# ALiBi bias tables added in PSUM by identity matmuls, in the attention of a hybrid decoder layer on eight cores

## The chip, the cores and the metric

The kernel runs on all eight cores of one Trainium2 chip (two dies of four cores). Each core has a matrix engine (PE; its weight loads are shown apart as PEld), a vector engine (DVE), a scalar engine (ACT), a general engine (POOL) and a queue engine (SP). The metric is the device time in microseconds of the slowest core. The cores share nothing in the work: each computes half of one sequence, with no exchange.

## The reference, cut to what matters

One decoder layer: a SwiGLU feed-forward block, a combined projection to q, k, v and u, a dilated sliding-window attention with ALiBi beside a state-space mixer, an output projection, and a second feed-forward block. Batch 4, sequence 8192, width 1024, 8 heads of 64. The part that the change touches is this one:

```
DILATED_BRANCHES = ((128, 1), (512, 4), (2048, 16))   # window, dilation
s = einsum('bhqe,bhke->bhqk', q, k) * 64 ** -0.5
steps = BLOCK + qi - ci                 # query 0..127 against 256 keys
bias = -slope[h] * steps * dilation
s = where(0 <= steps <= n_back and key_pos >= 0, s + bias, -inf)
p = exp(s - m);  o = p @ v / sum(p)     # branches merged by their denominators
```

So to every block of 128 queries by 256 keys a bias is added before the exponential. It depends on the head and the branch alone, and at the start of the sequence the older 128 keys are masked out.

## The kernel before, in words

The kernel runs in phases, with a barrier of all engines after each: `f1` (first feed-forward), `ip` (projection, with the generation of state-space weights mixed in), `at` (attention), `s2` (state-space mixer), `op` (output projection), `f2` (second feed-forward). Each engine has one list of instructions in program order. `P.op` adds one and names the buffers that it reads and writes, from which the semaphore waits follow; nothing reorders the lists.

In the attention phase every core works on 4096 queries. The outer loop is over four pairs of heads (`hp`). A pair loads qT, kT and vT (head dimension on the partitions, 64 for each head of the pair). Then, for each of three branches with dilation d of 1, 4 and 16:

- 48 blocks of vT are transposed on PE (L562, PSUM tile `att`) and copied into `vtok` by ACT and DVE.
- 64 blocks follow, 32 for each head of the pair. `stage_a` of a block multiplies two 128-key tiles of kT (64 partitions, the stationary operand) with a 128-query tile of qT (64 partitions, every d-th column) into PSUM tile `ats` (L590). DVE adds the bias table and writes f32 to SBUF tile `atsb` (L601; at the first block of a run in two pieces, L594 and L597). ACT takes the exponential into the bf16 tile `atpT` (L604). `stage_b` multiplies `atpT` with `vtok`, 128 partitions, twice into PSUM tile `ato` (L614), and DVE copies or adds that into `acc` in SBUF (L619, L623).
- `stage_b` of a block is issued two blocks behind its `stage_a`, so PE's list alternates: two score matmuls of block i, two output matmuls of block i-2. There are three `ats`, three `atsb`, three `atpT` and two `ato` buffers.

The weights of every matmul are loaded anew. After three branches DVE divides by the denominators in eight steps (L633 to L639), about 64 us with hardly any PE work. In all there are 4 x 3 x 64 = 768 blocks. The loads of the bias tables (`atab`, `btab`, f32) are issued first on SP's queue, and q, k and v stand behind them (L540 to L551). The identity matrix comes through POOL's queue, which converts f32 to bf16 on the way (L539).

Of the kernel before, what the change touches and what calls it, by code (L numbers as in the profile page):

```python
# [7 lines left out]
F32 = mybir.dt.float32  # L8
BF16 = mybir.dt.bfloat16
AF = mybir.ActivationFunctionType  # L10
# [225 lines left out]
def build(debug=None):  # L236
# [12 lines left out]
    atab_d = dt_("atab", [128, 24 * 256], F32, kind="ExternalInput").ap()  # L249
    btab_d = dt_("btab", [128, 24 * 128], F32, kind="ExternalInput").ap()  # L250
# [18 lines left out]
    with ExitStack() as gstack:  # L269
# [247 lines left out]
        def attn_phase():  # L517
            name = "at"
            KW = SEQ - 2048
            with ExitStack() as st:  # L520
                def S(nm, shape, dt):
                    return st.enter_context(nc.sbuf_tensor(name + nm, shape, dt))
                ident = S("ident", [128, 128], BF16)
                atab = S("atab", [128, 24, 2, 128], F32)
                btab = S("btab", [128, 24, 128], F32)
# [5 lines left out]
                sb = [S("sb%d" % i, [128, 2, 128], F32) for i in range(3)]  # L531
# [8 lines left out]
                P.op("sp", lambda e: e.dma_start(out=atab[:], in_=atab_d.rearrange("p (a b c) -> p a b c", a=24, b=2)), w=["atab"], dma=("at", "c1"))  # L540
                P.op("sp", lambda e: e.dma_start(out=btab[:], in_=btab_d.rearrange("p (a c) -> p a c", a=24)), w=["btab"], dma=("at", "c2"))
# [4 lines left out]
                for hp in range(4):  # L546
# [6 lines left out]
                    for br, d in enumerate((1, 4, 16)):  # L553
# [28 lines left out]
                        def stage_a(idx, h2, r_, n_, d=d, br=br, hp=hp, nblk=nblk, n0=n0):  # L582
                            rows = slice(h2 * 64, h2 * 64 + 64)
                            tix = (hp * 2 + h2) * 3 + br
                            kb = r_ + d * 128 * (n_ - 1)
                            qb = r_ + d * 128 * n_ - 2048
                            sbi = idx % 3
                            for hh in range(2):
                                k0 = kb + hh * 128 * d
                                P.op("pe", (lambda e, hh=hh, k0=k0: e.matmul(  # L590
                                    psS[sbi][:, hh, :], lhsT=kT[rows, k0:k0 + 127 * d + 1:d], rhs=qT[rows, qb:qb + 127 * d + 1:d],
                                    start=True, stop=True)), r=["kT", "qT"], w=[("psS", sbi)])
                            if n_ == n0:
                                P.op("dve", (lambda e: e.tensor_tensor(  # L594
                                    out=sb[sbi][:, 0, :], in0=psS[sbi][:, 0, :], in1=btab[:, tix, :], op=ALU.add)),
                                    r=[("psS", sbi), "btab"], w=[("sb", sbi)])
                                P.op("dve", (lambda e: e.tensor_tensor(  # L597
                                    out=sb[sbi][:, 1, :], in0=psS[sbi][:, 1, :], in1=atab[:, tix, 1, :], op=ALU.add)),
                                    r=[("psS", sbi), "atab"], w=[("sb", sbi)])
                            else:  # L600
                                P.op("dve", (lambda e: e.tensor_tensor(  # L601
                                    out=sb[sbi][:], in0=psS[sbi][:, 0:2, :], in1=atab[:, tix, :, :], op=ALU.add)),
                                    r=[("psS", sbi), "atab"], w=[("sb", sbi)])
                            P.op("act", (lambda e: e.activation(out=pT[sbi][:], in_=sb[sbi][:], func=AF.Exp, scale=0.125)),  # L604
                                 r=[("sb", sbi)], w=[("pT", sbi)])
# [651 lines left out]
def make_inputs(inputs):  # L1257
# [21 lines left out]
    btab_first = np.full((128, 24, 128), -240000.0, np.float32)  # L1279
    btab_second = np.ascontiguousarray(atab[:, :, 0, :])  # L1280
# [69 lines left out]
```

How the kernel before makes its waits and increments, by code:

```python
        def emit(eng_name, e):  # L186
            for o in streams[eng_name]:
                for d in o.waits:
                    if d.is_dma:
                        e.wait_ge(d.sem, d.val)
                    else:
                        assert d.count is not None
                        e.wait_ge(esem[d.eng], d.count)
                ins = o.fn(e)
                if o.is_nop:
                    continue
                if o.is_dma:
                    ins.then_inc(o.sem, 16)
                elif o.signaled:
                    ins.then_inc(esem[eng_name], 1)
```

## Time and profile before

| | us |
|---|---|
| median of 2 runs | 5885.8 (5882.21 and 5889.39) |
| profiled execution | 5768.0 |
| its span on the slowest core, core 0 | 5766.5 |
| spans of all cores | 5727.0 to 5766.5 |
| attention phase in it, first table load to the store of the last pair | about 2571 to 3612 |

The times in the traces are counted from the span's start. The durations are those of the profiled execution, which is 2% below the median of the runs. The clock that is granted to PE is shown as a share of full speed: 1.00 is 2.4 GHz, 0.50 is 1.2 GHz. Busy matmuls overlap each other, so the busy share of PE says little by itself; the starts say more.

### The profile page before, as it was taken

The page shows a single profiled execution, that of the slowest core. Times are in us where ns is not written, and L with a number is a line of the kernel's source. Part 1 is how long each engine was busy: PE and PEld are TensorE (multiplying, and loading weights), DVE is VectorE, ACT ScalarE, POOL GpSimd, SP SyncE. Part 2 cuts the span into 40 slices and gives each one's busy share as a digit, 9 for nine tenths or more (in the row PEclk, how much of TensorE's full clock was granted, in tenths as well). Part 3 has the DMA queues.
Part 4 walks back from the last instruction along what each step waited for, and adds up shares of the span by engine and source line. Part 5 has one row for each costly group of instructions (what it writes and reads, how often), then busy time and mean ns, then how long its engine had stood idle before and what let it go on. Part 6 is the DMA issues. An engine that isn't in the chain of part 4 may idle for free. (4 is left out here: it accounts for less than half of the span.)

```text
span 5766.5 us, 68678 instructions; the slowest of 8 cores (5727.0 to 5766.5 us)
## 1 busy us (share of the span) xinstructions
PE 4565.6 (79%) x20965; PEld 2023.1 (35%) x21312; DVE 2922.3 (51%) x5326; ACT 1459.6 (25%) x2533; POOL 69.2 (1%) x64
## 2 busy tenths in 40 slices
PE   6999999998999938778484755286695548999997
PEld 2444444443444413333132322132231213444443
DVE  2444444444444425427878888767762332333332
ACT  1222222221222101115242332154352211221121
POOL 0000000000000000000000000000000000000000
PEclk9999999999999969885555555698897778999998
DMA  9112111122121143240000000100003428212112
GB/s 150 37 52 51 37 45 37 52 62 70 52 58 53 37 94 117 67 156 1 37 1 37 30 8 1 51 15 15 15 1 95 146 99 146 59 44 73 44 44 59
DMA packets 189122, 324.60 MB, mean 56 GB/s; under 512 B 5856, under 2 KB 96864, under 8 KB 185696
## 3 DMA queue, kind: packets, MB, share of 16 engines
q0 software_dynamic: 53616, 96.01, 9.9%
q1 hardware_dynamic: 97200, 173.85, 9.0%
q10 hardware_dynamic: 37952, 50.33, 2.5%
q8 instruction: 184, 3.01, 0.2%
q14 instruction: 170, 1.39, 0.1%
HBM read 265.19 MB, written 100.66 MB: 63 GB/s over the span
## 5 line engine op out<-in xcount | busy, mean ns | idle before, releaser
L424 PE MATMUL f1pG<-f1hT,f1win 128*128 128x512 bf16 x2770 | 674.3, 385 | 23.4 <-DMA f1win<-ffn_w_in 18.0
L428 PE MATMUL f1pU<-f1hT,f1win 128*128 128x512 bf16 x2756 | 662.5, 380 | 14.7 <-DVE f1act L433 11.4
L444 PE MATMUL f1pY<-f1act,f1wout 128*128 128x512 bf16 x2756 | 623.4, 380 | 6.5 <-DMA f1wout<-ffn_w_out 3.4
L433 DVE TENSOR_TENSOR f1act<-f1sg,f1pU 128x512 bf16<-128x512 bf16 x352 | 240.2, 682 | 701.7 <-PE f1pU L428 590.8
L431 ACT ACTIVATE f1sg<-f1pG 128x512 bf16<-128x512 f32 x352 | 210.1, 597 | 935.8 <-PE f1pG L424 837.5
L492 PE MATMUL ipp<-iph,ipw 128*128 128x512 bf16 x1503 | 344.3, 385 | 74.3 <-DMA ipw<-w_mix_in 69.5
L424 PEld LDWEIGHTS f1pG<-f1hT,f1win 128*128 128x128 bf16 x2816 | 277.8, 99 | 355.1 <-issue 34.5
L428 PEld LDWEIGHTS f1pU<-f1hT,f1win 128*128 128x128 bf16 x2816 | 276.1, 98 | 349.6 <-issue 22.7
L604 ACT ACTIVATE atpT<-atsb 128x256 bf16<-128x256 f32 x768 | 317.4, 416 | 312.0 <-PE ats L590 136.0
L444 PEld LDWEIGHTS f1pY<-f1act,f1wout 128*128 128x128 bf16 x2816 | 275.7, 98 | 337.0 <-issue 5.8
L590 PE MATMUL ats<-atqT,atkT 64*128 64x128 bf16 x1536 | 368.5, 337 | 0.0
L433 DVE TENSOR_TENSOR f2act<-f2sg,f2pU 128x512 bf16<-128x512 bf16 x176 | 120.5, 684 | 451.3 <-PE f2pU L428 407.3
L424 PE MATMUL f2pG<-f2hT,f2win 128*128 128x512 bf16 x1380 | 333.3, 382 | 15.4 <-DMA f2win<-ffn_w_in 13.7
L614 PE MATMUL ato<-atpT,atvtok 128*128 128x128 bf16 x1536 | 294.1, 295 | 59.2 <-ACT atpT L604 19.2
L428 PE MATMUL f2pU<-f2hT,f2win 128*128 128x512 bf16 x1380 | 330.6, 380 | 1.6 <-issue 0.2
L444 PE MATMUL f2pY<-f2act,f2wout 128*128 128x512 bf16 x1379 | 310.8, 379 | 1.4
L562 PE MATMUL att<-atident,atvT 128*128 128x128 bf16 x576 | 74.1, 309 | 270.1 <-ACT atvtok L569 200.2
L1060 ACT ACTIVATE s2Hs<-s2a 128x512 bf16<-128x512 f32 x352 | 208.6, 597 | 293.8 <-PE s2a L1102 183.3
L1062 DVE CAST s2Hs<-s2a 128x512 bf16<-128x512 f32 x352 | 240.7, 690 | 62.2 <-PE s2a L1123 42.0
L601 DVE TENSOR_TENSOR atsb<-ats,atatab 128x256 f32<-128x256 f32 x600 | 253.1, 423 | 13.8 <-PE ato L614 2.2
L492 PEld LDWEIGHTS ipp<-iph,ipw 128*128 128x128 bf16 x1536 | 151.7, 99 | 248.2 <-issue 82.8
L331 DVE TENSOR_TENSOR f1sq<-f1ysb 128x512 bf16<-128x512 f32 x256 | 169.9, 685 | 135.6 <-ACT f1ysb L448 103.7
(184 smaller groups left out, 4990.6 us busy)
## 6 DMA issues: line engine op xcount, KB each, us to landing
f1xa<-xT SPq DMA_DIRECT2D x16, 2048.0 KB, 9.4
f1ysb<-xT POOLq DMA_DIRECT2D x16, 2048.0 KB, 15.3
h2T<-f1h2c SPq DMA_DIRECT2D x128, 128.0 KB, 1.7
x1T<-f1ysb SPq DMA_DIRECT2D x8, 2048.0 KB, 6.5
iph<-h2T SPq DMA_DIRECT2D x16, 1024.0 KB, 6.8
qkvuT<-ipstg ACTq DMA_DIRECT2D x8, 2048.0 KB, 12.7
opx<-x1T SPq DMA_DIRECT2D x8, 2048.0 KB, 8.9
x2T<-opx ACTq DMA_DIRECT2D x8, 2048.0 KB, 6.6
```

The lines of the kernel that those rows point to most:

```text
L424: P.op("pe", (lambda e, c=c, f=f, pb=pb: e.matmul(pG[pb][:], lhsT=win[:, c, f * 128:(f + 1) * 128], rhs=hT[:, c, :], start=(c == 0), stop= ...
L428: P.op("pe", (lambda e, c=c, f=f, pb=pb: e.matmul(pU[pb][:], lhsT=win[:, c, DFF + f * 128:DFF + (f + 1) * 128], rhs=hT[:, c, :], start=(c ...
L431: P.op("act", (lambda e, pb=pb: e.activation(out=sg[pb][:], in_=pG[pb][:], func=AF.Silu)), r=[("pG", pb)], w=[("sg", pb)])
L433: P.op("dve", (lambda e, pb=pb, f=f: e.tensor_tensor(out=act[:, f, :], in0=sg[pb][:], in1=pU[pb][:], op=ALU.mult)), r=[("sg", pb), ("pU", ...
L444: P.op("pe", (lambda e, j=j, f=f, pb=pb: e.matmul(pY[pb][:], lhsT=wout[:, f, j * 128:(j + 1) * 128], rhs=act[:, f, :], start=(f == 0), sto ...
L492: P.op("pe", (lambda e, k=k, cc=cc, pb=pb, slot=slot: e.matmul(pp[pb][:], lhsT=wmi[:, k, cc * 128:(cc + 1) * 128], rhs=hin[slot][:, k, :], ...
L590: P.op("pe", (lambda e, hh=hh, k0=k0: e.matmul(psS[sbi][:, hh, :], lhsT=kT[rows, k0:k0 + 127 * d + 1:d], rhs=qT[rows, qb:qb + 127 * d + 1: ...
L601: P.op("dve", (lambda e: e.tensor_tensor(out=sb[sbi][:], in0=psS[sbi][:, 0:2, :], in1=atab[:, tix, :, :], op=ALU.add)), r=[("psS", sbi), " ...
L604: P.op("act", (lambda e: e.activation(out=pT[sbi][:], in_=sb[sbi][:], func=AF.Exp, scale=0.125)), r=[("sb", sbi)], w=[("pT", sbi)])
L614: P.op("pe", (lambda e, hh=hh, vb=vb: e.matmul(psO[ob][:, 0:128], lhsT=vtok[:, vb, h2, :], rhs=pT[sbi][:, hh, :], start=(hh == 0), stop=(h ...
L1060: P.op("act", (lambda e: e.activation(out=dst, in_=psA[pb][:], func=AF.Copy)), r=[("psA", pb)], w=keys_w)
L1062: P.op("dve", (lambda e: e.tensor_copy(out=dst, in_=psA[pb][:])), r=[("psA", pb)], w=keys_w)
```

## The change

The bias tables are no longer added by DVE. On the host each f32 table is split into a bf16 part and a bf16 remainder (`hilo`). After each score matmul, PE adds both parts into the same PSUM tile by two matmuls whose stationary operand is the 128 x 128 identity. ACT then reads PSUM directly. The f32 tile `sb` and the DVE additions are gone. The tables in DRAM are twice as large and are loaded through POOL's converting queue, behind the identity, instead of SP's.

```
-                atab = S("atab", [128, 24, 2, 128], F32)
-                btab = S("btab", [128, 24, 128], F32)
+                atab = S("atab", [128, 2, 24, 2, 128], BF16)
+                btab = S("btab", [128, 2, 24, 128], BF16)
-                P.op("sp", lambda e: e.dma_start(out=atab[:], in_=atab_d...), w=["atab"], dma=("at", "c1"))
-                P.op("sp", lambda e: e.dma_start(out=btab[:], in_=btab_d...), w=["btab"], dma=("at", "c2"))
+                P.op("pool", lambda e: e.dma_start(out=atab[:], in_=atab_d...), w=["atab"], dma=("at", "c1"))
+                P.op("pool", lambda e: e.dma_start(out=btab[:], in_=btab_d...), w=["btab"], dma=("at", "c2"))
...
                             for hh in range(2):
                                 k0 = kb + hh * 128 * d
                                 P.op("pe", (lambda e, hh=hh, k0=k0: e.matmul(
                                     psS[sbi][:, hh, :], lhsT=kT[rows, ...], rhs=qT[rows, ...],
-                                    start=True, stop=True)), r=["kT", "qT"], w=[("psS", sbi)])
-                            (DVE tensor_tensor add of btab / atab, psS -> sb, one or two instructions)
-                            P.op("act", ... activation(out=pT[sbi][:], in_=sb[sbi][:], func=AF.Exp, scale=0.125))
+                                    start=True, stop=False)), r=["kT", "qT"], w=[("psS", sbi)])
+                                for hl in range(2):
+                                    if n_ == n0 and hh == 0:
+                                        tb_ = btab[:, hl, tix, :]
+                                    else:
+                                        tb_ = atab[:, hl, tix, hh, :]
+                                    P.op("pe", (lambda e, hh=hh, tb_=tb_, hl=hl: e.matmul(
+                                        psS[sbi][:, hh, :], lhsT=ident[:], rhs=tb_, start=False, stop=(hl == 1))),
+                                        r=["atab", "btab", "ident"], w=[("psS", sbi)])
+                            P.op("act", ... activation(out=pT[sbi][:], in_=psS[sbi][:, 0:2, :], func=AF.Exp, scale=0.125))
```

PE's list in the middle of the first loop of blocks, with d = 1, before (`ats` are scores from q and k, `ato` outputs, and the digit is the buffer):

```order
L614 MATMUL ato1<-atpT0,atvtok 128x128 [waits sem_act,sem_dve]
L614 MATMUL ato1<-atpT0,atvtok 128x128
L590 MATMUL ats0<-atqT,atkT 128x128 x2
L614 MATMUL ato0<-atpT1,atvtok 128x128 [waits sem_act,sem_dve]
L614 MATMUL ato0<-atpT1,atvtok 128x128
L590 MATMUL ats1<-atqT,atkT 128x128 x2
```

The same place in the changed kernel:

```order
L589 MATMUL ats0<-atqT,atkT 128x128
L597 MATMUL ats0<-atatab,atident 128x128 x2
L589 MATMUL ats0<-atqT,atkT 128x128
L597 MATMUL ats0<-atatab,atident 128x128 x2
L610 MATMUL ato1<-atpT1,atvtok 128x128 [waits sem_act,sem_dve]
L610 MATMUL ato1<-atpT1,atvtok 128x128
L589 MATMUL ats1<-atqT,atkT 128x128
L597 MATMUL ats1<-atatab,atident 128x128 x2
```

A block has eight matmuls instead of four, and each of its two score matmuls (64 partitions) now stands between matmuls of 128 partitions. The waits ahead of the output matmuls are as before.

POOL's list at the start of the phase, in the changed kernel:

```order
L538 DMA atident<-ident 128x128
L539 DMA atatab<-atab 128x12288
L540 DMA atbtab<-btab 128x6144
L541 MEMSET atvtok 128x48x64
L542 MEMSET atvtok 128x48x64 [waits sem_pool]
```

The two table loads moved here from the head of SP's list, and SP's list of the phase begins with qT.

The first bias matmuls on PE, after the first transposes, in the changed kernel:

```order
L561 MATMUL att1<-atident,atvT 128x128 x3
L589 MATMUL ats0<-atqT,atkT 128x128 [waits dsem_38,dsem_37]
L597 MATMUL ats0<-atbtab,atident 128x128 [waits dsem_35,dsem_36]
L597 MATMUL ats0<-atbtab,atident 128x128
L589 MATMUL ats0<-atqT,atkT 128x128
```

The waits on dsem_35 and dsem_36 are those on the two table loads, and they now stand in PE's list, once.

## Rows read from the trace of the kernel before

**Rows 1.** The page: span, busy time by engine, granted clock in 40 slices.
```profile
span 5766.5 us, 68678 instructions; the slowest of 8 cores (5727.0 to 5766.5 us)
PE 4565.6 (79%) x20965; PEld 2023.1 (35%) x21312; DVE 2922.3 (51%) x5326; ACT 1459.6 (25%) x2533; POOL 69.2 (1%) x64
PEclk9999999999999969885555555698897778999998
```
**Rows 2.** Windows over the twelve block loops: length, busy us (count) by engine, clock.
```profile
2605.20:2654.00 48.80, 42.40 (x256) 16.82 (x256) 41.76 (x131) 26.69 (x66) 0.00 (x0) 0.50 0.01 2
2662.40:2712.90 50.50, 43.37 (x259) 17.98 (x257) 45.07 (x137) 26.88 (x66) 0.00 (x0) 0.50 0.01 2
2721.60:2782.70 61.10, 59.27 (x257) 21.90 (x256) 49.16 (x161) 26.96 (x66) 0.00 (x0) 0.50 0.02 5
...
sum 639.30, PE 580.04 PEld 227.13 DVE 544.46 ACT 322.25 POOL 0.00; mean PE 48.34 PEld 18.93 DVE 45.37 ACT 26.85 POOL 0.00
```
**Rows 3.** Lines of the attention phase: busy us, mean ns, idle before and releasers.
```profile
L604 ACT ACTIVATE atpT<-atsb 128x256 bf16<-128x256 f32 x768 | 317.4, 416 | 312.0 <-PE ats L590 136.0 <-DVE atsb L601 67.5 <-DVE atacc L619 53.1
L601 DVE TENSOR_TENSOR atsb<-ats,atatab 128x256 f32<-128x256 f32 x600 | 253.1, 423 | 13.8 <-PE ato L614 2.2 <-PE ats L590 2.0 <-ACT atpT L604 1.3
L623 DVE TENSOR_TENSOR atacc<-atacc,ato 128x128 f32<-128x128 f32 x512 | 190.6, 372 | 21.1 <-PE ato L614 12.2 <-DVE atsb L601 2.9 <-PE ats L590 1.3
L619 DVE COPY atacc<-ato 128x128 f32<-128x128 f32 x256 | 72.9, 285 | 17.5 <-PE ato L614 10.5 <-PE ats L590 1.2
```
**Rows 4.** Timeline, loop of d = 1: start, length, engine and line.
```profile
2615.15 0.39 PE L590 MATMUL ats<-atqT,atkT 64*128 64x128 bf16 x2
...
2615.50 0.37 PE L614 MATMUL ato<-atpT,atvtok 128*128 128x128 bf16 x2
...
2615.80 0.13 PEld L590 LDWEIGHTS ats<-atqT,atkT 64*128 64x128 bf16 x2 [0.20 <-issue]
2615.80 0.39 PE L590 MATMUL ats<-atqT,atkT 64*128 64x128 bf16 x2
...
2616.46 0.28 PE L590 MATMUL ats<-atqT,atkT 64*128 64x128 bf16 x1
```
**Rows 5.** Timeline, loop of d = 4, PE.
```profile
2925.02 0.40 PE L590 MATMUL ats<-atqT,atkT 64*128 64x128 bf16 x2
...
2925.68 0.40 PE L590 MATMUL ats<-atqT,atkT 64*128 64x128 bf16 x2
```
**Rows 6.** Timeline, loop of d = 16, PE.
```profile
3000.45 0.39 PE L614 MATMUL ato<-atpT,atvtok 128*128 128x128 bf16 x2
...
3000.77 0.67 PE L590 MATMUL ats<-atqT,atkT 64*128 64x128 bf16 x2
...
3001.38 0.39 PE L614 MATMUL ato<-atpT,atvtok 128*128 128x128 bf16 x2
```
**Rows 7.** The tile ato: one matmul's duration, min/median/max ns.
```profile
L614 PE MATMUL ato<-atpT,atvtok x1536: 262/301/315, 2607.2 to 3543.2; 128*128 128x128 bf16 x192
```
**Rows 8.** Timeline, PE, from the last transposes to the first scores.
```profile
2604.22 1.01 PE L562 MATMUL att<-atident,atvT 128*128 128x128 bf16 x8 [0.47 <-ACT atvtok L569]
2605.16 0.71 PE L590 MATMUL ats<-atqT,atkT 64*128 64x128 bf16 x5
```
**Rows 9.** Windows of ten microseconds: two in the block loops, one in f1.
```profile
2730.00:2740.00 10.00, 9.60 (x43) 3.39 (x41) 7.96 (x27) 4.17 (x10) 0.00 (x0) 0.50 0.01 2
2870.00:2880.00 10.00, 9.30 (x56) 3.67 (x56) 9.16 (x28) 5.82 (x14) 0.00 (x0) 0.50 0.01 2
140.00:150.00 10.00, 9.95 (x46) 4.48 (x46) 3.79 (x6) 1.19 (x2) 0.00 (x0) 0.98 0.01 2
```
**Rows 10.** The page's group for f1's gate matmuls: busy us, mean ns of one.
```profile
L424 PE MATMUL f1pG<-f1hT,f1win 128*128 128x512 bf16 x2770 | 674.3, 385 | 23.4 <-DMA f1win<-ffn_w_in 18.0
```
**Rows 11.** Windows over the first loads, and over s2's converting loads (last column GB/s).
```profile
2571.40:2595.50 24.10, 0.00 (x0) 0.02 (x1) 0.00 (x0) 0.00 (x0) 5.90 (x3) 0.50 0.92 371
3630.00:3640.00 10.00, 5.80 (x16) 2.15 (x17) 8.43 (x32) 1.88 (x2) 0.00 (x0) 0.55 1.01 216
```
**Rows 12.** DMA issues: KB each, us to landing.
```profile
s2selT<-selT POOLq DMA_DIRECT2D x1, 2048.0 KB, 26.2
atatab<-atab SPq DMA_DIRECT2D x1, 3072.0 KB, 10.0
atbtab<-btab SPq DMA_DIRECT2D x1, 1536.0 KB, 13.4
```

More of the change, by code:

```diff
@@ L248, in build @@
     ident_d = dt_("ident", [128, 128], F32, kind="ExternalInput").ap()
-    atab_d = dt_("atab", [128, 24 * 256], F32, kind="ExternalInput").ap()
-    btab_d = dt_("btab", [128, 24 * 128], F32, kind="ExternalInput").ap()
+    atab_d = dt_("atab", [128, 2 * 24 * 256], F32, kind="ExternalInput").ap()
+    btab_d = dt_("btab", [128, 2 * 24 * 128], F32, kind="ExternalInput").ap()
     x1T = dt_("x1T", [D, HALF], F32, kind=dbg_kind).ap()
@@ L530, in attn_phase @@
                 acc = S("acc", [128, 2, HALF], F32)
-                sb = [S("sb%d" % i, [128, 2, 128], F32) for i in range(3)]
                 pT = [S("pT%d" % i, [128, 2, 128], BF16) for i in range(3)]
@@ L539, in attn_phase @@
                 P.op("pool", lambda e: e.dma_start(out=ident[:], in_=ident_d), w=["ident"], dma=("at", "c"))
-                P.op("sp", lambda e: e.dma_start(out=atab[:], in_=atab_d.rearrange("p (a b c) -> p a b c", a=24, b=2)), w=["atab"], dma=("at", "c1"))
-                P.op("sp", lambda e: e.dma_start(out=btab[:], in_=btab_d.rearrange("p (a c) -> p a c", a=24)), w=["btab"], dma=("at", "c2"))
+                P.op("pool", lambda e: e.dma_start(out=atab[:], in_=atab_d.rearrange("p (h a b c) -> p h a b c", h=2, a=24, b=2)), w=["atab"], dma=("at", "c1"))
+                P.op("pool", lambda e: e.dma_start(out=btab[:], in_=btab_d.rearrange("p (h a c) -> p h a c", h=2, a=24)), w=["btab"], dma=("at", "c2"))
                 P.op("pool", lambda e: e.memset(vtok[:, :, 0, 64:128], 1.0), w=["vones"])
@@ L591, in stage_a @@
                                     psS[sbi][:, hh, :], lhsT=kT[rows, k0:k0 + 127 * d + 1:d], rhs=qT[rows, qb:qb + 127 * d + 1:d],
-                                    start=True, stop=True)), r=["kT", "qT"], w=[("psS", sbi)])
[L593 to L605, printed above, removed]
+                                    start=True, stop=False)), r=["kT", "qT"], w=[("psS", sbi)])
[7 more added lines that the diff above has]
+                                        r=["atab", "btab", "ident"], w=[("psS", sbi)])
+                            P.op("act", (lambda e: e.activation(out=pT[sbi][:], in_=psS[sbi][:, 0:2, :], func=AF.Exp, scale=0.125)),
+                                 r=[("psS", sbi)], w=[("pT", sbi)])
                         def stage_b(idx, h2, r_, n_, d=d, br=br, hp=hp, nblk=nblk, n0=n0):
@@ L1278, in make_inputs, with hilo @@
                 atab[:, h * 3 + br, hh, :] = np.where(valid, -slopes[h] * d * steps * 8.0, -240000.0)
-    btab_first = np.full((128, 24, 128), -240000.0, np.float32)
-    btab_second = np.ascontiguousarray(atab[:, :, 0, :])
+    def hilo(t):
+        hi = t.astype(ml_dtypes.bfloat16).astype(np.float32)
+        lo = (t - hi).astype(ml_dtypes.bfloat16).astype(np.float32)
+        return np.ascontiguousarray(np.stack([hi, lo], axis=1))
+    btab_first = hilo(np.full((128, 24, 128), -240000.0, np.float32))
+    btab_second = hilo(np.ascontiguousarray(atab[:, :, 0, :]))
+    atab = hilo(atab)
     common["w_mix_in"] = np.ascontiguousarray(inputs["w_mix_in"][0], dtype=np.float32)
```

## The prediction, made before the changed kernel ran

> **What bounds the kernel now.** I read the page first. The change touches the attention phase alone, and there the granted clock is 0.5 in every slice [rows 1]. Then the windows over the twelve block loops: they take 639.3 us, 0.832 us for each of 768 blocks, and neither engine is idle long: DVE is busy 544 us, PE 580 us [rows 2]. The lines show what DVE does for a block: 423 ns of bias addition and 285 or 372 ns of accumulation [rows 3]. That looks like a kernel bound by DVE, with half of DVE's work about to go. The timeline says something else. In the loop of d = 1 the score matmuls of neighbouring blocks start at 2615.15, 2615.80 and 2616.46, every 0.655 us [rows 4]; with d = 4 it is 0.66 us [rows 5]; with d = 16 the outputs start at 3000.45 and 3001.38, every 0.93 us [rows 6]. What fills these periods on PE? A single output matmul lasts 0.26 to 0.315 us [rows 7], and eight transposes without a wait between them last 1.01 us, so they start every (1.01 - 0.31) / 7 = 0.10 us; five score matmuls in a row also start every (0.71 - 0.31) / 4 = 0.10 us [rows 8]. Four matmuls are thus 0.40 us of 0.655. The rest is two pauses of 0.1275 us. They stand where PE goes from matmuls of 128 partitions to those of 64, and back. The last output matmul before 2615.80 began at 2615.50 + 0.37 - 0.31 = 2615.56, and the weight load of the next score matmul starts only 0.24 us later, with PEld idle for 0.20 us and no semaphore named ("issue") [rows 4]. The same gap stands where nothing but the number of partitions changes and no data is late: the last of the eight transposes began at 2604.22 + 1.01 - 0.31 = 2604.92, and the first score matmul at 2605.16 [rows 8]. So the steady period is PE's, by count of matmuls and of such changes, and DVE adds hiccups to it: the real mean is 0.76 us for d = 1, 0.79 for d = 4 and 0.955 for d = 16 (loop lengths over 64) [rows 2].
>
> **The change part by part.**
> *DVE's additions go.* 600 long ones and 168 pairs leave DVE, and it keeps 285 to 372 ns for each block [rows 3]. This removes the hiccups: at most the distance from the real means to the steady periods, (0.832 - (0.655 + 0.66 + 0.93) / 3) x 768 = 64 us.
> *ACT reads PSUM.* The exponential takes 416 ns from SBUF [rows 3]. From PSUM it may be shorter or longer by some tens of ns. Hidden in either case under a block of over 1.3 us.
> *PE gets four matmuls for each block,* 3072 in all, each with its weight load. At the clock of this phase that is 4 x 0.10 = 0.40 us. The list goes q, I, I, q, I, I, V, V (q of 64 partitions; I and V of 128). Before, a block had two changes of the number of partitions; now there are four. By the row that is nearest, the same change in the same phase, each costs 0.1275 us. So the addition is 0.40 + 0.255 = 0.655 us, exactly what a block of d = 1 takes now. Bounds for one new pause: nothing, and 0.1275 us.
> *Strided queries.* The 0.275 us by which d = 16 is longer than d = 1 comes with its score matmuls (0.67 us for two against 0.39) [rows 4, 6]. They are as many as before, so it stays.
> New periods: 1.31, 1.32 and 0.93 + 0.655 = 1.585 us. Nothing hides them, since PE is then the engine that never waits: ACT needs 0.42 and DVE 0.37 us for a block. Output matmuls still wait for an exponential that was released a block and more earlier. Loops: 256 x (1.31 + 1.32 + 1.585) = 1079 us against 639.3, **+440 us**. The removed hiccups are inside this figure.
> *Waits in PE's list.* The two semaphore waits ahead of the outputs are the same as before, but they now follow a matmul of 128 partitions, without a pause that could cover them. In the worst case they cost what one matmul pitch does, 0.10 us: 77 us in all. I take nothing, as PE has a backlog at that point, and keep 77 for the range.
> *The table loads.* SP's queue is freed for q, k and v, and POOL's gets 3072 + 1536 KB to write. Loads that convert move 216 GB/s at best in this trace, plain ones 371 [rows 11]. So 4.7 MB at 216 is 22 us, and q, k and v (1024 + 1536 + 1536 KB, 4.2 MB) at 371 are 11 us: 33 us from 2572, or 2605. The first bias matmul stands behind transposes that now end at about 2605 [rows 8]. Since vT lands no later than now, I take +2 us. Bounds: -5, and +20, if the tables behave like the slower 26.2 us for a second load of 2048 KB [rows 12]. This happens once.
> *The clock.* For the sum I keep 0.50. In the block loops PE was busy for 9.3 and 9.6 of 10 us and the clock stayed at 0.50 [rows 9]. The share of time in which the array takes in columns is also nearly what it was: 0.80 of 1.31 us after, 0.40 of 0.655 before.
> Transposes, divisions, stores and all other phases are as they were. **Sum: 5768.0 + 440 + 2 = 6210 us** for an execution like the profiled one (+7.7%). The runs shown have their median 118 us above it; nothing in the attention phase would make that distance shrink, so I carry it over: 5885.8 + 442 = **6328 us**.
>
> **A rule on the pauses.** The rows show a gap of 0.24 us at each change between 128 and 64 partitions; they show it only between tiles of different purpose (transposes, scores, outputs) and never between a score and an identity matmul. The Trainium skill (TensorEngine Tiling (Array Packing), Key Properties) says that changing the tiling mode drains the TensorE. It counts a contraction of 64 as a mode of its own. By this rule every change pays, four in a block: the sum above. Without it the gaps could belong to the hand-over between stages, two in a block as now: the first rival.
>
> **The rivals.**
> *1. Only the hand-over pauses.* The new changes inside a block cost nothing. Period 0.655 + 0.40 = 1.055, 1.06 and 1.33 us: loops 882 us, +243, so 6013, or **6131** by the runs. For it: no row has the new pair of neighbours. Against it: transposes to scores, a quite different hand-over, has the same 0.24 us [rows 8]. Chance 0.07.
> *2. The clock rises (not slower).* PE has nothing left to wait for in these loops, and in f1, where it streams without a pause, the clock is 0.98 [rows 9]. There a matmul of 512 columns starts every 9.95 / 46 = 0.216 us, so one of 128 takes 0.055. What lies behind the stream hardly shrinks: 385 ns less 216 is 169 at full clock [rows 10], 310 less 100 is 210 at half [rows 7]. So a pause would be 0.1275 x 0.8 = 0.10 us, between 0.064 and 0.1275. Period 8 x 0.055 + 4 x 0.10 = 0.84 us, and 1.115 with d = 16: loops 715 us, +78 with the tables, 5846 or **5964** by the runs, +1.3%. With all at its best (pause 0.064, strided reads twice as fast) the loops are 573 us, -64; with all at its worst 800, +163. It turns faster than now where a pause is under 0.075 us. For it: no wait of PE is left. Against it: PE busy 96% at 0.50 [rows 9], the pauses themselves, and twelve starts from half clock, since transposes with waits or long divisions stand ahead of each loop. Chance 0.12.
> The Trainium skill (TensorE: Matmul & The Clock Gate, "Why this matters for your kernels") says to keep TensorE continuously busy to get past its throttled state. By that rule alone this rival would be the forecast; the two rows at 0.50 with PE hardly ever idle do not agree with it.
> *3. No pause anywhere and full clock.* PE needs 0.44 us for a block, ACT 0.42. Loops 256 x (0.45 x 2 + 0.715) = 413 us, -224: 5544, or **5662** by the runs. It needs the gaps now seen to come from something that the identity matmuls fill. Against it: the gap with "issue" and no releaser. Chance 0.03.
> Something else slower: 0.02.
>
> **How the numbers follow.** The forecast has the remaining 0.76, and the predicted time is its own: 6328 us. The range reaches down to rival 1, 6131, rounded to 6125, which also takes in the forecast without the 118 us (6210). It reaches up to 6328 + 77 + 20 = 6425, rounded to 6420. Left out are rivals 2 and 3 and a little beyond the top: under 0.2. About 2% is what a measurement of this kernel can tell from no change. Slower by over 2%: forecast, rival 1, the unnamed rest and the worse part of rival 2, 0.76 + 0.07 + 0.02 + 0.03 = 0.88. Within 2%: most of rival 2, 0.08. Faster: rival 3 and a sliver of rival 2, 0.04.
>
> **What would show it.** In the changed profile the block loops of d = 1 should have scores that start every 0.65 us, in pairs to a block of 1.31 us; a gap of some 0.2 us between a score matmul and the identity matmul behind it, with "issue" and no semaphore; DVE and ACT waiting for PE nearly all the time; a clock of 0.50 from 2600 on; and phases behind the attention shifted by about 440 us, not changed. The prediction fails if the clock in the loops reads 1.00, if identity matmuls start 0.10 us after a score matmul, or if PE waits for ACT or DVE.

## The result, and the profile after

The changed kernel is slower: the ratio of its time to that of the kernel before is 1.0796, 95% interval 1.0771 to 1.082. All its runs have their median at 6424.45 us (11 runs), those of the kernel before at 5885.8 us (now 10 runs). The ratio compares only executions in which no die had a lower granted clock than the other; some runs of both kernels had one, which is why the medians lie above the profiled executions (6243.2 and 5768.0 us). The prediction was 442 us on 5768.0, a ratio of 1.077, and 6328 us for the median, between 6125 and 6420.

The head of the changed kernel's page answers to [rows 1]:

```profile
span 6241.7 us, 71938 instructions; the slowest of 8 cores (6202.6 to 6241.7 us)
PE 5105.4 (82%) x24384; PEld 2348.5 (38%) x24384; DVE 2648.7 (42%) x4390; ACT 1436.8 (23%) x2533; POOL 70.3 (1%) x66
PEclk8999999999999699755555555569889777999998
```

DVE is relieved by 274 us and PE's busy time rises by 540. The stretch at clock 0.5 (the digit 5 in the row PEclk) grew from seven slices of 144 us to nine of 156 us. The windows over the block loops (core 4, the slowest here; columns as in [rows 2]) show where:

```profile
2628.97:2713.15 84.18, 83.78 (x515) 43.85 (x515) 18.82 (x65) 24.97 (x66) 0.00 (x0) 0.50 0.01 1
2721.46:2806.65 85.19, 84.69 (x515) 44.73 (x515) 24.94 (x65) 24.91 (x66) 0.00 (x0) 0.50 0.01 1
2815.12:2917.85 102.73, 102.25 (x513) 48.83 (x512) 24.02 (x65) 24.92 (x66) 0.00 (x0) 0.50 0.01 2
...
sum 1088.13, PE 1082.60 PEld 549.40 DVE 270.96 ACT 299.19 POOL 0.00; mean PE 90.22 PEld 45.78 DVE 22.58 ACT 24.93 POOL 0.00
```

The loops take 1088 us instead of 639: +449 (+447 where the windows of the kernel before are cut in the same way, which gives 641.0). Each of the four loops of a kind has nearly the same length, and the clock is 0.50 throughout. Lines of the page, with mean ns and what ended the idle time, show who waits now (to be read against [rows 3]):

```profile
L597 PE MATMUL ats<-atatab,atident 128*128 128x128 bf16 x2736 | 541.6, 302 | 0.0
L600 ACT ACTIVATE atpT<-ats 128x256 bf16<-128x256 f32 x768 | 294.4, 383 | 781.0 <-PE ats L597 767.8
L619 DVE TENSOR_TENSOR atacc<-atacc,ato 128x128 f32<-128x128 f32 x512 | 195.4, 382 | 555.8 <-PE ato L610 554.7
L610 PE MATMUL ato<-atpT,atvtok 128*128 128x128 bf16 x1536 | 319.9, 313 | 5.5 <-DVE atacc L619 3.9
L589 PEld LDWEIGHTS ats<-atqT,atkT 64*128 64x128 bf16 x1536 | 181.4, 118 | 300.8 <-issue 300.8
```

ACT spends nearly all of its idle time in the loops waiting for PE, and so does DVE; PE waits for no one but itself: the weight loads of the score matmuls stand still for 300.8 us in all, 0.196 us each, with the releaser "issue". One block of d = 1 on the timeline (start, length, engine and line), against [rows 4]:

```profile
2640.31 0.29 PE L589 MATMUL ats<-atqT,atkT 64*128 64x128 bf16 x1
...
2640.53 0.40 PE L597 MATMUL ats<-atatab,atident 128*128 128x128 bf16 x2
...
2640.85 0.10 PEld L589 LDWEIGHTS ats<-atqT,atkT 64*128 64x128 bf16 x1 [0.20 <-issue]
2640.86 0.29 PE L589 MATMUL ats<-atqT,atkT 64*128 64x128 bf16 x1
...
2641.07 0.40 PE L597 MATMUL ats<-atatab,atident 128*128 128x128 bf16 x2
...
2641.26 0.42 PE L610 MATMUL ato<-atpT,atvtok 128*128 128x128 bf16 x2
2641.61 0.10 PEld L589 LDWEIGHTS ats<-atqT,atkT 64*128 64x128 bf16 x1 [0.20 <-issue]
2641.61 0.29 PE L589 MATMUL ats<-atqT,atkT 64*128 64x128 bf16 x1
```

From 2640.31 to 2641.61 a block takes 1.30 us. From a single score matmul to the identity matmul behind it PE takes 0.22 us (2640.31 to 2640.53, 2640.86 to 2641.07), although matmuls of one kind start every 0.10 us [rows 8]. From a pair of identity matmuls to the next score it takes 0.33 us. But identity and output matmuls, all of 128 partitions, follow each other without a gap: the identity pair starts at 2641.07 and the output pair at 2641.26.

Outside the loops one thing in the attention phase moved: the first wait of PE for vT. These are the waits of the kernel before (core 0), then of the changed one (core 4): total, times, longest.

```profile
PE att L562 <- DMA atvT<-qkvuT: 69.8, 4, 35.4
```
```profile
PE att L561 <- DMA atvT<-qkvuT: 82.5, 4, 47.6
```

Core by core the longest wait rose from between 35.3 and 37.1 us to between 43.0 and 47.6, by 7 to 12 us on each of the eight. The phase from its first load on SP's queue to its last store takes 3611.94 - 2571.38 = 1040.6 us before and 4082.69 - 2584.58 = 1498.1 after, +457.5. The loops give 447 to 449 of that and the wait for vT 12, both to within the few us by which such windows can be cut differently. The other 18 us between the profiled executions (475 in all) lie outside the attention, 13 of them ahead of it, where the instructions are the same. On core 0 the attention of the changed kernel begins at 2558.22, 13 us earlier than in the kernel before and not later, so these 18 us differ with the core and the execution that is read.

### The profile page after: what moved, and what is told of

Read it like the earlier page. It is cut to its first block and busy times, and to the rows that moved or that the text cites. A ratio compares the mean times of both kernels' runs of the same rounds, so it can differ in the third digit from the quotient of the medians.

```text
span 6241.7 us, 71938 instructions; the slowest of 8 cores (6202.6 to 6241.7 us)
## 1 busy us (share of the span) xinstructions
PE 5105.4 (82%) x24384; PEld 2348.5 (38%) x24384; DVE 2648.7 (42%) x4390; ACT 1436.8 (23%) x2533; POOL 70.3 (1%) x66
## 5 line engine op out<-in xcount | busy, mean ns | idle before, releaser
L428 PE MATMUL f1pU<-f1hT,f1win 128*128 128x512 bf16 x2816 | 680.2, 385 | 11.5 <-DVE f1act L433 11.5
L597 PE MATMUL ats<-atatab,atident 128*128 128x128 bf16 x2736 | 541.6, 302 | 0.0
L589 PE MATMUL ats<-atqT,atkT 64*128 64x128 bf16 x1536 | 516.5, 336 | 0.0
L600 ACT ACTIVATE atpT<-ats 128x256 bf16<-128x256 f32 x768 | 294.4, 383 | 781.0 <-PE ats L597 767.8
L619 DVE TENSOR_TENSOR atacc<-atacc,ato 128x128 f32<-128x128 f32 x512 | 195.4, 382 | 555.8 <-PE ato L610 554.7
L610 PE MATMUL ato<-atpT,atvtok 128*128 128x128 bf16 x1536 | 319.9, 313 | 5.5 <-DVE atacc L619 3.9
L589 PEld LDWEIGHTS ats<-atqT,atkT 64*128 64x128 bf16 x1536 | 181.4, 118 | 300.8 <-issue 300.8
```

The costliest lines, as they stand in the source:

```text
L428: P.op("pe", (lambda e, c=c, f=f, pb=pb: e.matmul(pU[pb][:], lhsT=win[:, c, DFF + f * 128:DFF + (f + 1) * 128], rhs=hT[:, c, :], start=(c ...
L589: P.op("pe", (lambda e, hh=hh, k0=k0: e.matmul(psS[sbi][:, hh, :], lhsT=kT[rows, k0:k0 + 127 * d + 1:d], rhs=qT[rows, qb:qb + 127 * d + 1: ...
L597: P.op("pe", (lambda e, hh=hh, tb_=tb_, hl=hl: e.matmul(psS[sbi][:, hh, :], lhsT=ident[:], rhs=tb_, start=False, stop=(hl == 1))), r=["ata ...
L600: P.op("act", (lambda e: e.activation(out=pT[sbi][:], in_=psS[sbi][:, 0:2, :], func=AF.Exp, scale=0.125)), r=[("psS", sbi)], w=[("pT", sbi)])
L610: P.op("pe", (lambda e, hh=hh, vb=vb: e.matmul(psO[ob][:, 0:128], lhsT=vtok[:, vb, h2, :], rhs=pT[sbi][:, hh, :], start=(hh == 0), stop=(h ...
```

## The experiments

My theory: PE pauses for 0.11 to 0.13 us at half clock whenever the number of partitions over which its matmuls contract changes between 64 and 128, in either direction, and each block of the changed kernel has four such changes instead of two. The rivals: the identity matmuls themselves, or their accumulation into PSUM that was just written, are the cost; or the pause belongs to a hand-over between stages; or the kernel before was bound by DVE.

**e1_grouped.** The order of the matmuls, with the start and stop flags that this order needs.
```
                            for hh in range(2):  (score matmul)
-                               ... start=True, stop=False)
-                               for hl in range(2): (identity matmul of this hh)
+                               ... start=(hh == 0), stop=False)
+                           for hh in range(2):
+                               for hl in range(2): (identity matmul), stop at the last of the four
```


> The changed kernel with the eight matmuls of a block in another order: both score matmuls (64 partitions) first, then the four identity matmuls, then the outputs. Same matmuls, two changes of the number of partitions for a block instead of four. Theory (each change pauses PE by about 0.12 us): the block of d = 1 goes from 1.316 to about 1.08 us, the loops lose 768 x 0.24 = 180 us, and the run is about 3% shorter than the changed kernel, still some 4.5% longer than the kernel before. The clock should stay at 0.50, but this is where it could start to rise, since pauses are only a fifth of the block. Rival (the loss is the four added matmuls and their weight loads, or an accumulation into PSUM that was just written, wherever they stand): the block stays within 0.03 us of 1.316.

Ratio to the kernel before 1.0508 (1.043 to 1.0586). Timeline of PE, d = 1:
```profile
2640.31 0.39 PE L589 MATMUL ats<-atqT,atkT 64*128 64x128 bf16 x2
2640.63 0.61 PE L598 MATMUL ats<-atatab,atident 128*128 128x128 bf16 x4
2641.03 0.42 PE L611 MATMUL ato<-atpT,atvtok 128*128 128x128 bf16 x2
2641.39 0.39 PE L589 MATMUL ats<-atqT,atkT 64*128 64x128 bf16 x2
```
A block takes 1.08 us and the loops 909 us, 180 below the changed kernel. That is the number that was expected. The same eight matmuls are cheaper by 0.23 us if two changes are taken out, so the rival "the matmuls themselves" falls. Two score matmuls in a row start 0.39 - 0.29 = 0.10 us apart, so a matmul of 64 partitions is not slow in itself. The clock stayed at 0.50, with PE busy for 69.25 of the 69.65 us of the first loop.

**e2_high_only.** One identity matmul behind each score instead of two.
```
-                                for hl in range(2):
+                                for hl in range(1):
...
-                                        ... start=False, stop=(hl == 1)))
+                                        ... start=False, stop=True))
```


> The changed kernel with the high bf16 part of the tables alone: one identity matmul behind each score matmul instead of two (the bias loses its remainder). Two matmuls fewer for a block, but still four changes of the number of partitions. Theory: only the pitch of two matmuls goes, 2 x 0.107 us, so the block of d = 1 takes 1.10 us and the loops lose 164 us; the gaps of 0.22 us (score to identity) and 0.247 us (identity to score) stay. Rival (the identity matmuls themselves carry the loss of 0.65 us a block): half of it goes, 0.33 us a block, 250 us in all, and the block takes 0.99 us.

The loops are 925 us, 163 less than in the changed kernel, against 164 expected. PE's timeline:
```profile
2620.39 0.29 PE L589 MATMUL ats<-atqT,atkT 64*128 64x128 bf16 x1
2620.61 0.29 PE L597 MATMUL ats<-atatab,atident 128*128 128x128 bf16 x1
2620.83 0.29 PE L589 MATMUL ats<-atqT,atkT 64*128 64x128 bf16 x1
2621.05 0.29 PE L597 MATMUL ats<-atatab,atident 128*128 128x128 bf16 x1
```
Score and identity alternate every 0.22 us, in both directions. Two matmuls less in each of 768 blocks saved 163 us, 0.106 us each, and the rest of the 0.22 us, about 0.11 us, is what a change costs. No ratio to the kernel before can be given for this run; the spans of its cores in the profiled execution are 6026.0 to 6058.7 us.

**e3_padded.** Keys are held twice, with zeros in the other head's 64 partitions, and the scores contract over 128.
```
-                kT = S("kT", [128, KW], BF16)
+                kT = S("kT", [128, 2, KW], BF16)
+                P.op("pool", lambda e: e.memset(kT[64:128, 0, :], 0.0), w=["vones"])
+                P.op("pool", lambda e: e.memset(kT[0:64, 1, :], 0.0), w=["vones"])
...              (one load of 64 partitions for each head of the pair)
-   lhsT=kT[rows, k0:k0 + 127 * d + 1:d], rhs=qT[rows, qb:qb + 127 * d + 1:d],
+   lhsT=kT[:, h2, k0:k0 + 127 * d + 1:d], rhs=qT[:, qb:qb + 127 * d + 1:d],
```


> The changed kernel with the keys held twice, each head's 64 partitions with zeros in the other 64, so that score matmuls contract over 128 partitions (the same result, the same number of matmuls, no change of the number of partitions anywhere in the loops). Theory: all four pauses go. At half clock the block of d = 1 is 8 x 0.107 = 0.86 us; with no pause left the clock should rise, as in f1, and then the block is bounded by PE's 8 x 0.056 = 0.45 us and ACT's 0.38, with d = 16 some 0.3 us longer for the strided queries. Loops: about 440 us with the clock up (the run about 5550 to 5650 us in an execution like the profiled one, 2 to 4% below the kernel before), about 730 us with the clock at 0.50 (some 1.5% above it). Rival (pauses belong to the hand-over between stages, not to the number of partitions): the block stays near 1.3 us and nothing moves.

Ratio 0.9771 (0.9729 to 0.9813): faster than the kernel before, with the identity matmuls in, though the interval leaves open whether by the full 2%. Windows over the loops:
```profile
2616.95:2648.75 31.80, 31.27 (x518) 29.81 (x517) 18.86 (x65) 24.96 (x66) 0.00 (x0) 0.98 0.01 3
2656.20:2694.35 38.15, 37.72 (x518) 37.37 (x517) 25.20 (x65) 25.13 (x66) 0.00 (x0) 0.96 0.01 3
2702.25:2755.35 53.10, 52.59 (x514) 38.88 (x512) 24.29 (x65) 25.14 (x66) 0.00 (x0) 0.96 0.02 3
...
sum 493.73, PE 487.38 PEld 425.22 DVE 273.35 ACT 300.81 POOL 0.00; mean PE 40.61 PEld 35.44 DVE 22.78 ACT 25.07 POOL 0.00
```
The same 6144 matmuls as in the changed kernel (3072 of them with the identity), 493.7 us instead of 1088, and the clock is 0.95 to 0.98 in the twelve loops. PE's timeline without a gap, at full clock:
```profile
2626.66 0.22 PE L594 MATMUL ats<-atqT,atkT 128*128 128x128 bf16 x1
2626.72 0.27 PE L602 MATMUL ats<-atatab,atident 128*128 128x128 bf16 x2
2626.83 0.22 PE L594 MATMUL ats<-atqT,atkT 128*128 128x128 bf16 x1
2626.89 0.28 PE L602 MATMUL ats<-atatab,atident 128*128 128x128 bf16 x2
```
Scores and identities follow at 0.055 us each. In the loops nothing but the number of partitions of the scores changed; the accumulation and the order are those of the changed kernel. So neither the hand-over between stages nor the accumulation into PSUM that was just written is what pauses PE. The loops were expected at 440 us with the clock up. Most of what is missing is in d = 4 and d = 16: 38.15 us for 64 blocks of d = 4 is 0.60 us each, where 0.45 was expected (see e8). Outside the loops the padding has a price: the longest wait for vT is 48.1 to 53.6 us over the cores, 1 to 8 us more than on the same cores of the changed kernel.

**e4_no_bias.** The identity matmuls are left out and nothing takes their place.
```
-                                for hl in range(2):
-                                    ... (identity matmul)
```


> The changed kernel without any bias (left out: the ALiBi and mask addition; the table loads stay): scores, exponential from PSUM, outputs. It shows what DVE's additions cost in the kernel before. Theory (the steady period was PE's, with four matmuls and two pauses): 0.655, 0.66 and 0.93 us for d of 1, 4 and 16, 575 us for the loops, about 1% below the kernel before, and the clock stays at 0.50. Rival (the kernel before was bound by DVE, as its busy time suggests): with DVE at 0.28 to 0.37 us a block the loops fall well below that, to 0.4 to 0.45 us a block, 4 to 5% below the kernel before.

The loops take 577 us (expected 575) at clock 0.50, the profiled spans are 5696.9 to 5724.5 us. Two rows of PE, 0.65 us apart:
```profile
2630.02 0.39 PE L589 MATMUL ats<-atqT,atkT 64*128 64x128 bf16 x2
...
2630.68 0.39 PE L589 MATMUL ats<-atqT,atkT 64*128 64x128 bf16 x2
```
Leaving out all of DVE's bias work gains 641 - 577 = 64 us in the loops, no more. So the kernel before was bound by PE's four matmuls and two pauses, and DVE's additions cost it these 64 us on top.

**e6_before_alternating.** The kernel before, with PE's list as score, output, score, output.
```
+                            for part in range(2):
-                            stage_a(idx, ...); stage_b(idx - LAG, ...)
+                                stage_a(idx, part, ...); stage_b(idx - LAG, part, ...)
```


> The kernel before with the order of PE's four matmuls changed from score, score, output, output to score, output, score, output. No matmul is added, but a block has four changes of the number of partitions instead of two. Theory (a change costs 0.11 to 0.13 us by itself): the steady periods become about 0.89, 0.90 and 1.16 us, the loops about 755 us against 639, the run 2% longer than the kernel before. Rival (the identity matmuls' accumulation or weight loads made the changed kernel slow, not the changes): the loops stay within 15 us of 639.

Ratio 1.0343 (1.0313 to 1.0373), loops 835 us, 196 above the kernel before instead of the 116 expected. Rows of PE:
```profile
2610.76 0.28 PE L590 MATMUL ats<-atqT,atkT 64*128 64x128 bf16 x1
2610.98 0.29 PE L616 MATMUL ato<-atpT,atvtok 128*128 128x128 bf16 x1
2611.20 0.29 PE L590 MATMUL ats<-atqT,atkT 64*128 64x128 bf16 x1
2611.44 0.27 PE L616 MATMUL ato<-atpT,atvtok 128*128 128x128 bf16 x1
2611.64 0.28 PE L590 MATMUL ats<-atqT,atkT 64*128 64x128 bf16 x1
```
The gaps are those of the theory, 0.20 to 0.24 us from every start to the next, 0.88 us for a block. So changes cost time without any identity matmul. But the mean block is 834.55 / 768 = 1.09 us, where 0.98 was expected. The 755 us that I named were the steady periods alone, and I compared them with the 639 of the kernel before, which hold up to 64 us of hiccups. Two more changes at 0.117 us (e1) in 768 blocks are 180 us of the 196. The other 16 us are longer hiccups: one output matmul in the same loop starts 0.43 us behind the score ahead of it (2610.13 to 2610.56). Which wait they come from is not shown.

**e5, e9, e12: the padded kernel before.** The padding of e3 in the kernel before, where DVE adds the bias; then the same with three blocks of lag.
```
-                        LAG = 2
+                        LAG = 3
-   sb, pT, psS: for i in range(3), sbi = idx % 3
+   sb, pT, psS: for i in range(4), sbi = idx % 4
```


> The kernel before (bias added by DVE) with the keys held twice and zero-padded to 128 partitions, so that no matmul in the block loops has 64. Theory: the two pauses of a block go, PE needs 4 x 0.107 = 0.43 us at half clock, and DVE becomes the bound: an addition of 423 ns and an accumulation of 285 or 372 ns started back to back about every 0.60 (d = 1) to 0.67 us. Loops about 64 x (0.61 + 0.67 + 0.70) x 4 = 507 us against 639, the run 2 to 2.5% below the kernel before. It then equals the padded identity version within 1%. Rival (DVE bounded the kernel before already): the loops stay at 620 us or more.

Ratio 0.9909 (0.9834 to 0.9984), loops 600 us, not 507. The pauses went, but the rival was half right: something else held DVE's pace, at 0.73 to 0.85 us a block. Windows over its first loops of d = 1 and d = 16:
```profile
2616.21:2662.95 46.74, 35.73 (x260) 22.66 (x259) 38.18 (x131) 26.80 (x66) 0.00 (x0) 0.50 0.01 2
2728.97:2783.15 54.18, 48.47 (x258) 24.07 (x256) 48.44 (x161) 27.18 (x66) 0.00 (x0) 0.50 0.02 4
```
No matmul in these loops has 64 partitions, and yet the clock is 0.50 in all twelve of them. The absence of pauses did not raise it: here PE waits for other engines instead.

> The padded version of the kernel before, with the outputs issued three blocks behind the scores instead of two and four buffers each for ats, atsb and atpT instead of three. It asks why the padded kernel before took 0.73 to 0.85 us a block, where DVE's work alone would give 0.60 to 0.67. Theory A (the chain addition, exponential, output, accumulation does not fit into two blocks, so DVE waits): with a third block of slack the loops fall to about 64 x (0.62 + 0.68 + 0.70) x 4 = 512 us, 2% below the kernel before. Theory B (each DVE instruction costs more than its start-to-start distance in the best stretches shows, so DVE is simply full): the loops stay within 15 us of 602.

Windows over its loops:
```profile
2819.05:2855.65 36.60, 28.58 (x262) 18.45 (x261) 35.13 (x131) 27.00 (x66) 0.00 (x0) 0.80 0.01 2
2863.30:2906.75 43.45, 37.39 (x260) 22.50 (x259) 41.70 (x137) 26.79 (x66) 0.00 (x0) 0.50 0.01 2
2915.08:2964.65 49.57, 47.85 (x258) 24.97 (x256) 45.30 (x161) 27.04 (x66) 0.00 (x0) 0.50 0.03 6
...
sum 518.13, PE 450.91 PEld 260.25 DVE 488.04 ACT 323.64 POOL 0.00; mean PE 37.58 PEld 21.69 DVE 40.67 ACT 26.97 POOL 0.00
```
518 us, where theory A said 512: the chain from addition to accumulation did not fit into two blocks. DVE is now busy for 488 of 518 us. With d = 1 the clock rose too, to between 0.80 and 0.91, so that loop gained from two things; with d = 4 and 16 it stayed at 0.50, and the third block of lag with its fourth buffers took them from 49.58 to 43.45 and from 54.18 to 49.57 us.

> The padded kernel before with three blocks of lag once more, for its time: its loops were 518 us, 121 us below the kernel before, and the time of its first run was not comparable. Theory (the loops are all that changed): 2% below the kernel before, 5645 to 5665 us where that takes 5769. Rival (POOL's clearing of the zero halves or the split key loads cost time elsewhere): less than 1.5% below it.

The loops were 518 us again, and the attention phase 921 us against 1040.6. The fastest of its executions took 5654.8 us, inside the 5645 to 5665 that were expected, but for neither run can a ratio to the kernel before be given, so the 2% stay open.

**e10_before_lag3.** The lag of three and the four buffers alone, in the kernel before, with scores of 64 partitions.

> The kernel before with three blocks of lag and four buffers, scores still of 64 partitions. Theory (its steady period is PE's with two pauses, and what lies above it are waits that more lag absorbs): blocks of 0.66, 0.67 and 0.94 us, loops 581 us against 639, the run 1% below the kernel before. Rival (PE's pauses do not bound it, the chain or DVE does): with less than 15 us gained in the loops, or with more than 90 us gained, the account of the pauses in the kernel before is wrong.

Ratio 0.9918 (0.9896 to 0.994), within 2% of the kernel before; loops 587 us against 581 expected. So 52 to 54 of the 64 us that DVE's additions cost could be had without taking them away.

**e11_tables_sp and e7_padded_tables_sp.** Tables as bf16 in DRAM, loaded by SP's queue behind the first vT; in the changed kernel, and in e3's.
```
-   P.op("pool", ... dma_start(out=atab[:], in_=atab_d...)   (f32 in DRAM, both tables)
+   if hp == 0:
+       P.op("sp", ... dma_start(out=atab[:], in_=atab_d...)  (bf16 in DRAM, after q, k and v)
```


> The changed kernel with nothing altered but the table loads: bf16 in DRAM, issued on SP's queue behind the first q, k and v. Theory (the converting loads share the DMA engines with q, k and v, and PE waits for vT 47 us instead of 35 at the start of the phase): that wait falls below 30 us, the loops stay at 1088 us, and the run is 10 to 20 us shorter than the changed kernel, so 7.5 to 7.8% above the kernel before. Rival (the longer wait came from the phase before): the wait stays above 40 us.

```profile
PE att L562 <- DMA atvT<-qkvuT: 64.1, 4, 30.4
```
The longest wait for vT falls from 47.6 to 30.4 us between the slowest cores, just short of the "below 30" that was expected, and by 12 to 21 us core by core. The loops stay at 1088.1 us and the phase takes 4051.61 - 2571.12 = 1480.5 us, 17.6 less. The edit changes three things at once (no conversion, half the bytes to read, the tables behind vT on one queue), and no run takes them apart. No ratio can be given for this run.

> The padded version of the changed kernel, with the tables in DRAM as bf16 already (half the bytes to read, no conversion) and loaded by SP's queue behind the first q, k and v instead of POOL's. Theory (the two converting loads share the DMA engines with q, k and v and delay vT by some 12 us at the start of the phase): the first transposes start about 12 us earlier after the phase's start, the tables still land before the first identity matmul or within 5 us of it, and the run is 10 to 15 us shorter than the padded version. Rival (the loads cost nothing, and the later start is the phase before): no difference beyond 5 us.

Ratio 0.9741 (0.9719 to 0.9763) against 0.9771 of e3; the longest wait for vT went from 50.1 to 31.3 us, the loops did not move (494.5). The intervals overlap, so here the shorter wait is shown and the shorter run is not.

**e8_padded_contiguous_q.** As e7, and POOL copies the queries of d = 4 and d = 16 into contiguous tiles once for each pair.
```
+                    for d_ in (4, 16):
+                        P.op("pool", (lambda e, d_=d_: e.tensor_copy(
+                            out=qP[d_][:].rearrange("p (r n i) -> p n r i", r=d_, i=128),
+                            in_=qT[:].rearrange("p (n i r) -> p n r i", r=d_, i=128))), ...
-   rhs=qT[:, qb:qb + 127 * d + 1:d]
+   rhs=qP[d][:, c_:c_ + 128]      (qT for d = 1)
```


> As the one before, and POOL copies the queries of d = 4 and d = 16 once for each pair of heads into contiguous tiles, so that the score matmuls no longer read every 4th or 16th column. Theory (at full clock a score matmul with stride 16 takes 0.21 us and one with stride 4 takes 0.096, against 0.056 contiguous): the block of d = 16 goes from 0.83 to about 0.52 us and that of d = 4 from 0.60 to about 0.51, the loops from 495 to about 395 us, and the run is about 100 us below the padded version, 4% below the kernel before. Rival (the 0.27 us of d = 16 are not the strided read of the queries but that of the keys in the weight loads, which stays): the loops of d = 16 stay near 53 us. A cost may come up where POOL's copies delay the loop of d = 4.

Ratio 0.9591 (0.9563 to 0.9618), the fastest version here. Windows over its loops:
```profile
2594.07:2628.05 33.98, 32.44 (x518) 30.73 (x517) 18.84 (x65) 25.01 (x66) 1.20 (x1) 0.93 0.03 6
2635.33:2670.25 34.92, 34.48 (x518) 31.77 (x517) 25.40 (x65) 25.11 (x66) 1.20 (x1) 0.94 0.01 3
2677.94:2712.05 34.11, 33.66 (x514) 31.88 (x512) 24.78 (x65) 25.13 (x66) 1.12 (x1) 0.96 0.11 25
...
sum 406.11, PE 397.76 PEld 373.44 DVE 276.21 ACT 300.37 POOL 8.18; mean PE 33.15 PEld 31.12 DVE 23.02 ACT 25.03 POOL 0.68
```
The loop of d = 16 goes from 53 to 34 us and that of d = 4 from 38 to 35, 406 us in all where about 395 was expected. The strided read of the queries was nearly all of the extra time of d = 16. The keys are still strided, and cost a little: in the tile view (duration of one, min/median/max ns) the weight loads of d = 4 and 16 take longer than those of d = 1.
```profile
L606 PEld LDWEIGHTS ats<-atqP,atkT x1024: 110/142/169, 2635.2 to 3294.7; 128*128 128x128 bf16 x171
L606 PEld LDWEIGHTS ats<-atqT,atkT x512: 95/98/152, 2594.0 to 3211.1; 128*128 128x128 bf16 x171
```

## Why the prediction was right

*The bound of the kernel before.* Read from starts, not from busy time: 0.655 us of PE for a block of d = 1, with DVE adding hiccups worth at most 64 us. e4 gave 577 us for the loops, 64 less than the 641 of the kernel before by the same windows; e10 gave 587. Right.

*The pauses.* Two more changes and four more matmuls, 0.655 us a block. Measured: blocks of 1.30 us, loops 1088 us against 1079 predicted. e1 and e2 split the price nearly as it was split: 0.23 us for two changes, 0.21 us for two matmuls. A change had been put a little too high (0.1275 us; e1 and e2 give 0.11 to 0.12) and a matmul a little too low (0.10 against 0.107); the two errors cancel, since the addition has the same four matmuls and two changes as the old period from which both were read. One sign was wrong: scores do not start every 0.65 us but 0.55 and 0.75 us apart in turn (2640.31, 2640.86, 2641.61), because the outputs stand in every second interval. And the profile books the pause as "issue" mostly on the weight loads that go back to 64 partitions (0.20 us at each of 1536); behind a single score it shows in the starts. The pause stands between score and identity matmuls too (2640.31 to 2640.53), where rival 1 would have none, and is gone when all have 128 partitions (e3). The rule of the Trainium skill (TensorEngine Tiling (Array Packing), Key Properties), that changing the tiling mode drains the TensorE, agrees with both.

*The waits in PE's list.* Taken at nothing, with 77 us in the range. Identity and output matmuls follow without a gap (2641.07 and 2641.26), and the page books 5.5 us of waiting ahead of all 1536 output matmuls. Right.

*ACT.* 383 ns from PSUM against 416 from SBUF, hidden, as was said.

*The clock.* It stayed at 0.50 in the changed kernel and in e1, and rose in e3, where no pause and hardly a wait was left. So rival 2 did not happen here, but its mechanism exists. That the pauses alone hold the clock down is not shown: in e5 they are gone and it is 0.50 all the same. The advice of the Trainium skill (TensorE: Matmul & The Clock Gate, "Why this matters for your kernels"), to keep TensorE continuously busy to get past its throttled state, agrees with e3 (31.27 of 31.80 us busy, at 0.98) and would have misled for the changed kernel: PE was busy for 83.78 of 84.18 us by the profile, at 0.50. The profile's busy time covers the pauses, since a matmul is drawn 0.29 us long and the next starts 0.22 us after it.

*The table loads.* The term that was off: +2 us taken, bounds -5 and +20, and +12 measured between the slowest cores, 7 to 12 core by core. I had argued that vT lands no later, as SP's queue is freed for q, k and v. It landed 33.7 us after its issue instead of 22.0, though it was issued (2585.43) just before the first table load on POOL's queue (2585.58). In e11, with the tables behind it, vT landed after 16.3 us. So the table loads beside it are what held it up; whether by their conversion, their bytes or their place is open.

*The 118 us.* I carried over the distance between median and profiled execution as it was. For the changed kernel it is 6424.45 - 6243.2 = 181 us. The median that I named, 6328, is thus 96 us too low, and the measured one lies 4 us above the top of my range, 6420. The ratio is the better measure: 1.077 predicted and 1.0796 measured.

## What to carry to other kernels

Before moving additions onto the matrix engine, look at which partitions its neighbours in the list use: a matmul of 64 partitions between those of 128 costs as much again as itself on either side. Group them (1.0796 became 1.0508 here), or pad the contraction with zeros. Padding costs a second copy of the keys in SBUF and a few us at the start. It paid most together with the identity matmuls (e3, 0.9771), where PE waited for nobody and the clock rose; in the kernel before it gave 0.9909 (e5), and the clock stayed at 0.50. So the change that lost 8% comes out ahead of the kernel before once its neighbours fit. Not all of that is its own: the padded kernel before with three blocks of lag has loops of 518 us, where e3 has 494. And read the period from starts: an engine that is 85% busy, as DVE was in the loops, may be a passenger.

## What the runs showed of the hardware

- A change between matmuls of 64 and 128 partitions costs about 0.11 us at half clock, in both directions, beside the 0.107 us of a matmul of 128 columns (e2: alternating every 0.22 us). No loop here has such a change at full clock.
- PE's busy share in the profile does not tell the clock: 0.50 at 83.78 us busy in 84.18 (changed kernel), 0.98 at 31.27 in 31.80 (e3), 0.80 at 28.58 in 36.60 and 0.50 at 47.85 in 49.57 (both e9). Taking the pauses away was not enough to raise it: e5 has none and is at 0.50 in all loops. What decides is open.
- A moving operand with a stride of 16 columns is slow also at full clock: 53.2 us for 64 blocks against 34.1 with contiguous queries (e7's and e8's loops of d = 16). Strided keys in the weight loads cost little: a median of 142 ns for a load against 98 ns, and in e8 loops of 34.0 to 35.2 us with d = 4 and 16 against 31.9 to 34.0 with d = 1.
- Two converting loads (4608 KB written) on POOL's queue held up a plain load that was issued just before them on SP's: vT landed 33.7 us after its issue, against 22.0 in the kernel before, where the f32 tables stood ahead of it on its own queue, and 16.3 in e11.
